# Class-sorted keys, token factors from a diagonal, and LayerNorm sums on VectorE in a macaron block

### What does this kernel compute?

```python
def conformer_conv(u, dw_kernel, dw_bias, ln_gain, ln_bias, w_out):
    a, b = jnp.split(u, 2, axis=-1)
    z = a * jax.nn.sigmoid(b)
    z = depthwise_causal_conv(z, dw_kernel) + dw_bias      # 31 taps
    mu = jnp.mean(z, axis=-1, keepdims=True)
    var = jnp.mean(jnp.square(z - mu), axis=-1, keepdims=True)
    z = (z - mu) * lax.rsqrt(var + EPS) * ln_gain + ln_bias
    return jax.nn.silu(z) @ w_out

# attention: three groups of four heads of 128, (window, dilation) = (128, 1), (512, 4), (2048, 16)
# query t attends to t - dilation * j, j = 0 .. window / dilation, with a bias -slope * dilation * j
# groups are merged by their softmax denominators; q, k, v come from RMSNorm(x) @ w_in
```

### Which lines change?

The token columns that serve as keys and values of dilation 4 and 16 are taken with strides 2 and 4, so that each residue class is one block; the turned queries are stored sorted by class. Each class of queries is scored against its own keys alone, and a row of scores has 768 columns where it had 1,280. The distance table is laid out to match, and the output is put back in order when it is rounded. The token factors (1/rms per token, on partitions) come from a product of the row factors with the identity, summed along the row, on VectorE. The channel sums of LayerNorm are added on VectorE down to one tile, and TensorE multiplies that one tile. The first mean stands two gate slabs earlier in TensorE's queue, and 18 of the convolution's steps are made ahead of the keys.

```diff
-KEYS = sum(hi - lo for lo, hi in SPAN)
+SCORED = (3 * P, 2 * P, P)
+KEYS = sum(SCORED)
+CLASSES = 4
+IN_CLASS = P // CLASSES
+CLASS_ORDER = (0, 2, 1, 3)
+VALUE_COLUMNS = (tuple(slice(NEAR + b * P, NEAR + (b + 1) * P) for b in range(3)),
+                 (slice(P, OWN, 2), slice(P + 1, OWN, 2), slice(OWN, OWN + P)),
+                 tuple(slice(c, 4 * P, CLASSES) for c in CLASS_ORDER))
...
@@ value_slab @@
-                        t = slice(SPAN[g][0] + b * P, SPAN[g][0] + (b + 1) * P)
+                        t = VALUE_COLUMNS[g][b]
...
@@ TensorE, ahead of the convolution inputs @@
-            statistics(1, lambda h: bank(4 + h)[:, 0:PART])
-            for b, t in enumerate(TOKEN_BLOCKS):
-                end = pe.matmul(bank(4)[:, PART + b:PART + b + 1], acc[:, t:t + P], mean_ones[:, 0:1],
-                                start=True, stop=True)
-            end.then_inc(mean_ready, 1)
+            statistics(1, lambda h: bank(4 + h)[:, 0:PART]).then_inc(mean_ready, 1)
...
-            def channel_mean(done):
-                src = y if done is y_mean_ready else y_square
-                for i in range(KT):
-                    end = pe.matmul(bank(LN_BANK)[:, 0:P], mean_ones, src[:, i, :], start=(i == 0), stop=(i == KT - 1))
-                end.then_inc(done, 1)
+            def channel_mean(n, done):
+                pe.wait_ge(y_summed, n)
+                pe.matmul(bank(LN_BANK)[:, 0:P], mean_ones, ln_rstd[:, :], start=True, stop=True).then_inc(done, 1)
...
@@ scores @@
-                for g in range(GROUPS):
-                    end = pe.matmul(bank(SCORE_BANKS[m][g])[:, 0:BLOCKS[g] * P], q_t[g][:, m, :], k_t[g][:, m, :],
-                                    start=True, stop=True)
-                    end.then_inc(scores_ready, 1)
+                near, middle, far = (bank(b) for b in SCORE_BANKS[m])
+                pe.matmul(near[:, 0:3 * P], q_t[0][:, m, :], k_t[0][:, m, :], start=True, stop=True).then_inc(scores_ready, 1)
+                for c in range(2):
+                    rows = cols(c, 2 * IN_CLASS)
+                    pe.matmul(middle[rows, 0:P], q_t[1][:, m, rows], k_t[1][:, m, c:2 * P:2], start=True, stop=True)
+                pe.matmul(middle[:, P:2 * P], q_t[1][:, m, :], k_t[1][:, m, 2 * P:3 * P], start=True, stop=True).then_inc(
+                    scores_ready, 1)
+                for n, c in enumerate(CLASS_ORDER):
+                    rows = cols(n, IN_CLASS)
+                    end = pe.matmul(far[rows, 0:P], q_t[2][:, m, rows], k_t[2][:, m, c:4 * P:CLASSES], start=True, stop=True)
+                end.then_inc(scores_ready, 1)
...
@@ attend @@
-                for g in range(GROUPS):
-                    for b in range(BLOCKS[g]):
-                        end = pe.matmul(bank(WEIGHT_BANKS[m][0])[:, 0:P], v_tok[g][:, b, cols(m)], p_t[:, cols(n)],
-                                        start=(n == 0), stop=(n == KEYS // P - 1))
-                        n += 1
+                for b in range(3):
+                    pe.matmul(dst[:, 0:P], v_tok[0][:, b, cols(m)], p_t[:, cols(b)], start=(b == 0), stop=False)
+                for c in range(2):
+                    rows = cols(c, 2 * IN_CLASS)
+                    pe.matmul(dst[:, rows], v_tok[1][:, c, cols(m)], p_t[:, cols(3)][:, rows], start=False, stop=False)
+                for n in range(CLASSES):
+                    rows = cols(n, IN_CLASS)
+                    pe.matmul(dst[:, rows], v_tok[2][:, n, cols(m)], p_t[:, cols(5)][:, rows], start=False, stop=False)
+                pe.matmul(dst[:, 0:P], v_tok[1][:, 2, cols(m)], p_t[:, cols(4)], start=False, stop=True).then_inc(o_ready, 1)
...
@@ TensorE's order @@
             scores(3)
+            channel_mean(1, y_mean_ready)
             gate_slabs(0, 6, 8)
-            pe.wait_ge(conv_step, CONV_STEPS)
-            pe.wait_ge(p_t_made, 6)
-            channel_mean(y_mean_ready)
             attend(1)
             turn_weights(2)
             gate_slabs(1, 0, 2)
-            pe.wait_ge(y_squared, 1)
-            channel_mean(y_var_ready)
+            channel_mean(2, y_var_ready)
...
@@ ScalarE @@
-            a.activation(tok_rstd[:, :], bank(4)[:, PART:PART + len(TOKEN_BLOCKS)], ACT.Sqrt,
-                         bias=eps[:, :]).then_inc(rooted, 1)
...
-                for n in range(3):
+                for n in range(2):
                     width = min(512, KEYS - 512 * n)
-                    act.wait_ge(p_turned, 3 * m + n + 1)
+                    act.wait_ge(p_turned, 2 * m + n + 1)
...
@@ VectorE @@
+            def token_factor(b):
+                if b:
+                    dve.wait_ge(token_made, b)
+                v.scalar_tensor_tensor(ln_rstd[:, :], rstd[:, TOKEN_BLOCKS[b]], 1.0, ident, ALU.mult, ALU.mult,
+                                       accum_out=tok_rstd[:, b:b + 1]).then_inc(token_made, 1)
...
+            def add_pair(q):
+                dve.wait_ge(conv_step, 2 * TAPS * q)
+                if q > 2:
+                    dve.wait_ge(pairs_added, q - 2)
+                v.tensor_tensor(y_pairs[:, 0:2], y[:, 0:2] if q == 2 else y_pairs[:, 0:2], y[:, 2 * q - 2:2 * q],
+                                ALU.add).then_inc(pairs_added, 1)
+                if q == 4:
+                    dve.wait_ge(pairs_added, 3)
+                    v.tensor_tensor(ln_rstd[:, :], y_pairs[:, 0], y_pairs[:, 1], ALU.add).then_inc(y_summed, 1)
...
-            at_slab(S_Q[2] + 3)
+            for g in range(GROUPS):
+                at_slab(S_Q[g] + 3)
+                conv_steps(6)
...
             v.tensor_tensor(y_square[:, :, :], y[:, :, :], y[:, :, :], ALU.mult).then_inc(y_squared, 1)
+            dve.wait_ge(y_squared, 1)
+            v.tensor_tensor(y_square[:, 0:4], y_square[:, 0:4], y_square[:, 4:8], ALU.add).then_inc(squares_added, 1)
+            dve.wait_ge(squares_added, 1)
+            v.tensor_tensor(y_square[:, 0:2], y_square[:, 0:2], y_square[:, 2:4], ALU.add).then_inc(squares_added, 1)
+            dve.wait_ge(squares_added, 2)
+            v.tensor_tensor(ln_rstd[:, :], y_square[:, 0], y_square[:, 1], ALU.add).then_inc(y_summed, 1)
```

More of the change, by code:

```diff
@@ L53 @@
 BLOCKS = tuple((hi - lo) // P for lo, hi in SPAN)
-KEYS = sum(hi - lo for lo, hi in SPAN)
[L55 to L59, removed]
+SCORED = (3 * P, 2 * P, P)
+KEYS = sum(SCORED)
+KEY_AT = (0, 3 * P, 5 * P, KEYS)
+CLASSES = 4
+IN_CLASS = P // CLASSES
+CLASS_ORDER = (0, 2, 1, 3)
+OLDER = slice(P, OWN)
+VALUE_COLUMNS = (tuple(slice(NEAR + b * P, NEAR + (b + 1) * P) for b in range(3)),
+                 (slice(P, OWN, 2), slice(P + 1, OWN, 2), slice(OWN, OWN + P)),
+                 tuple(slice(c, 4 * P, CLASSES) for c in CLASS_ORDER))
+TOKEN_BLOCKS = VALUE_COLUMNS[2] + VALUE_COLUMNS[1] + VALUE_COLUMNS[0]
+FIRST_BLOCK = (7, 4, 0)
+OWN_BLOCK = 6
+TOKEN_FROM = (0, 0, 0, 2, 3, 4, 5, 7, 10)
 CHUNKS = (4, 4, 3, 3, 4, 4)
@@ L233, in build_block @@
         eps = alloc("eps", [P, 1])
-        scores_odd = alloc("scores_odd", [P, KEYS])
-        rstd = scores_odd[:, 0:TOKENS]
-        gain_row = scores_odd[:, 0:D_MODEL]
+        scores_and_gain = alloc("scores_and_gain", [P, D_MODEL])
+        scores_odd = scores_and_gain[:, 0:KEYS]
+        rstd = scores_and_gain[:, 0:TOKENS]
+        gain_row = scores_and_gain[:, 0:D_MODEL]
         f2 = raw[:, 2 * STAGE - 2:2 * STAGE, :]
@@ L256, in build_block @@
             p_t = alloc("p_t", [P, KEYS], F32, attention)
+            alloc("p_place", [P, 4 * P], F32, attention)
             gates = alloc("gates", [P, 2, D_MODEL], F32, attention)
@@ L263, in build_block @@
             late_raw = alloc("late_raw", [P, 2, 2 * SLAB], F32, attention)
-            alloc("attention_rest", [P, 2 * KT * TOKENS - KEYS - 2 * D_MODEL - 2 * SLOTS * P - 2 * KT * P - 4 * SLAB], F32,
+            alloc("attention_rest", [P, 2 * KT * TOKENS - KEYS - 4 * P - 2 * D_MODEL - 2 * SLOTS * P - 2 * KT * P - 4 * SLAB], F32,
                   attention)
@@ L271, in build_block @@
         with ExitStack() as values:
-            alloc("values_place", [P, KEYS + 2 * D_MODEL + 2 * SLOTS * P + 2 * KT * P + 4 * SLAB + 768], F32, values)
+            alloc("values_place", [P, 2 * KT * TOKENS], F32, values)
             value_raw = alloc("value_raw", [P, 2, 2 * SLAB], F32, values)
@@ L313, in build_block @@
             scores_even = alloc("scores_even", [P, KEYS], F32, mixer)
+            y_pairs = alloc("y_pairs", [P, 4, P], F32, mixer)
             s_buf = (scores_even, scores_odd)
@@ L327, in build_block @@
             sq_row = alloc("sq_row", [P, 512], F32, last)
-            alloc("ln_place", [P, KT * 2 * CONV_EACH + KEYS + P - 3 * D_MODEL - 512], F32, last)
+            alloc("ln_place", [P, KT * 2 * CONV_EACH + KEYS + 5 * P - 3 * D_MODEL - 512], F32, last)
             key_raw = alloc("key_raw", [P, 3, 2 * SLAB], F32, last)
@@ L403, in build_block @@
         y_mean_ready, y_centred, y_squared = sem("y_mean_ready"), sem("y_centred"), sem("y_squared")
```

(82 more changed lines are left out.)

### Where does the old version spend its time?

The page is one execution under the profiler, slowest core; times in us unless marked ns, Lnnn a source line. Parts: engine busy times, 40 slices in busy tenths (PEclk is TensorE's granted clock), DMA queues, the critical chain, the costliest instruction groups (busy, mean ns, idle before and its releaser), DMA issues.

```text
span 844.7 us, 12426 instructions; the slowest of 8 cores (841.3 to 844.7 us)
## 1 busy us (share of the span) xinstructions
PE 834.6 (99%) x4942; PEld 788.5 (93%) x4942; DVE 673.0 (80%) x988; ACT 395.7 (47%) x492; POOL 27.3 (3%) x23
## 2 busy tenths in 40 slices
PE   8999999999999999999999999999999999999997
PEld 7999999999999999999999989988997888988886
DVE  4889987756677677775776976967999997999997
ACT  5534343413323324431443344465224579788885
POOL 0000000000000000000000431100000000000000
PEclk9999999999999999999999999999999999999999
DMA  8320231411322322151115124458332399999992
GB/s 243 109 99 1 100 88 63 150 50 50 100 64 87 100 63 88 50 151 50 50 54 196 51 100 181 151 201 253 114 130 100 122 310 312 300 344 342 345 331 87
DMA packets 21225, 122.07 MB, mean 145 GB/s; under 512 B 2480, under 2 KB 2864, under 8 KB 9392
## 3 DMA queue, kind: packets, MB, share of 16 engines
q1 hardware_dynamic: 20016, 118.57, 41.9%
q10 hardware_dynamic: 1008, 2.19, 0.8%
q0 software_dynamic: 144, 0.52, 0.3%
HBM read 120.74 MB, written 0.52 MB: 144 GB/s over the span
## 4 chain that ended last, share of the span: by engine, by line
PE 91%; DVE 4%; ACT 2%; DMA 1%; issue 1%; SPq 0%; DVEq 0%; ACTq 0%
PE ps L594 11%; PE ps L596 11%; PE ps L595 11%; PE ps L682 10%; PE ps L685 9%; PE ps L686 9%; PE ps L628 9%; PE ps L624 8%; PE ps L626 8%; DVE w_lo L1463 2%; DMA raw<-w_slabs 1%; PE ps L875 1%; PE ps L900 1%; ACT w_hi L1145 1%; PE ps L890 0%
## 5 line engine op out<-in xcount | busy, mean ns | idle before, releaser
L1131 ACT ACTIVATE w_hi<-raw 128x1024 fp32r<-128x1024 f32 (+2 forms) x112 | 101.1, 908 | 158.9 <-PE ps L682 62.7
L1454 DVE TENSOR_TENSOR w_lo<-raw,w_hi 128x1024 fp32r<-128x1024 f32 (+2 forms) x112 | 115.7, 1039 | 45.4 <-ACT w_hi L1131 44.7
L1145 ACT ACTIVATE w_hi<-raw 128x1024 fp32r<-128x1024 f32 x88 | 92.2, 1057 | 81.6 <-PE ps L594 77.5
L1463 DVE TENSOR_TENSOR w_lo<-raw,w_hi 128x1024 fp32r<-128x1024 f32 x88 | 107.7, 1237 | 19.8 <-ACT w_hi L1145 19.0
L624 PE MATMUL ps<-f_hi,w_hi 128*128 128x352 f32 x352 | 112.2, 321 | 0.0
L626 PE MATMUL ps<-f_lo,w_hi 128*128 128x352 f32 x352 | 112.1, 321 | 0.0
L682 PE MATMUL ps<-h_hi,w_hi 128*128 128x352 f32 x288 | 92.7, 322 | 0.0
L685 PE MATMUL ps<-h_lo,w_hi 128*128 128x352 f32 x288 | 92.6, 322 | 0.0
L686 PE MATMUL ps<-h_hi,w_lo 128*128 128x352 f32 x288 | 92.5, 321 | 0.0
L628 PE MATMUL ps<-f_hi,w_lo 128*128 128x352 f32 x352 | 85.0, 323 | 0.0
L594 PE MATMUL ps<-h_hi,w_hi 128*128 128x288 f32 (+2 forms) x224 | 71.7, 320 | 0.0
(11 more groups left out here) (224 smaller groups left out, 1771.5 us busy)
## 6 DMA issues: line engine op xcount, KB each, us to landing
raw<-w_slabs SPq DMA_DIRECT2D x59, 1024.0 KB, 5.5
raw<-w_slabs SPq DMA_DIRECT2D x18, 768.0 KB, 6.5
key_raw<-w_slabs SPq DMA_DIRECT2D x12, 1024.0 KB, 21.1
late_raw<-w_slabs SPq DMA_DIRECT2D x10, 1024.0 KB, 19.7
last_raw<-w_slabs SPq DMA_DIRECT2D x6, 1024.0 KB, 26.3
raw<-w_slabs SPq DMA_DIRECT2D x20, 256.0 KB, 5.1
later_raw<-w_slabs SPq DMA_DIRECT2D x3, 1024.0 KB, 22.2
value_raw<-w_slabs SPq DMA_DIRECT2D x2, 1024.0 KB, 14.6
```

The source lines that it names most:

```text
L1131: a.activation(ringed(w_hi, first, n, wide), staged(d, at, n, wide), ACT.Copy).then_inc(granule_rounded, n)
L1454: v.tensor_tensor(ringed(w_lo, first, n, wide), staged(d, at, n, wide), ringed(w_hi, first, n, wide).bitcast(F32), ALU.subtract).then_inc( ...
L1463: v.tensor_tensor(ring_slab(w_lo, s), raw_slab(s), ring_slab(w_hi, s).bitcast(F32), ALU.subtract).then_inc(slab_split, 1)
```

### How long did it take before?

| what | value |
|---|---|
| time, median of 3 (lowest to highest) | 847.17 us (847.16 to 862.38) |
| the profiled execution's own time | 846.68 us |
| its span (slowest core; fastest core) | 844.7 us (841.3) |
| PE, PEld busy | 834.6 us (99%), 788.5 us (93%) |
| DVE, ACT busy | 673.0 us (80%), 395.7 us (47%) |
| mean granted TensorE clock per core | 0.996 to 1.000 |
| HBM read | 120.74 MB, 144 GB/s over the span |
| chain that ended last, by engine | PE 91%, DVE 4%, ACT 2%, DMA 1% |

### What did the forecast say?

The prediction took TensorE, busy 99% of the span, as the bound. Its terms summed to 6.6 us, of which about 4.5 us would arrive given full DMA engines: 842.7 us, range 839.8 to 846.8 us.

### Faster or slower?

The kernel needs nearly the same time, 0.46% more.

| what | value |
|---|---|
| time, median of 6 (lowest to highest) | 851.16 us (850.5 to 908.31) |
| the kernel before, in the same comparison, median of 6 | 862.04 us (847.16 to 863.12) |
| ratio of the undisturbed executions | 1.0046, 95% interval 1.0033 to 1.006 |
| the profiled execution's own time; its span | 851.45 us; 849.7 us |

The change makes the kernel slower, by about 4 us. The medians of all executions mislead here: in some executions of either kernel the cores of one die run at a lower clock and the time is longer; the ratio leaves these out.

A forecast was written before the change was run, and what follows sets the result against it.

The forecast's parts named there:

- The work removed from TensorE: On TensorE's queue: token factors, channel means, transposes and narrow value products together taken off, 6.6 us.
- the token factors: On TensorE: their fourteen passes go, 1.46 us, ahead of the stretch where the DMA engines are full.
- the two channel means: On TensorE: each sums eight tiles in 1.78 us and keeps one, 0.22 us; 3.1 us saved for both.
- a slot's transposes: On TensorE: transposes fall from ten to six per slot, saving 0.44 us each time, 1.75 us over four.
- The scores: On TensorE: as many columns streamed as before (2.15 us), in eight matmuls for three, so nothing counted.
- the value products: On TensorE: 1,280 columns fall to 768, still ten matmuls; at most 0.1 us per slot, 0.3 us in all.
- The argument about narrow products: Value products: a 128-column pass takes 0.111 us, a single-column one 0.104, so six narrow ones save at most 0.1 us per slot.
- What would take part of the gain away: DMA engines full from 675 us; savings behind that must fit the slack after the last load, estimated 2 to 3 us.
- count nothing for VectorE: VectorE sheds about 512 columns per slot and takes tile adds and ten diagonal products in idle time; no cost counted.
- The way to slower: Strided columns as weights and in scores hold TensorE up: 10% on about 100 us, some 852 us; over 2% slower, 0.02.

### Why was the prediction wrong?

The prediction was 842.7 us, a gain of 4.5; the changed kernel took 851.2, 0.46% slower than before.

- **The step that failed, and the main cause.** The prediction priced only what the change takes away or adds and put the products that it does not touch at nothing, without a reason. They cost more than all that was saved. The change grew one small tile from 28 to 40 bytes and shrank another by 1,024, which moved most of TensorE's operands by 992 bytes, and the untouched products became slower. Against the same program with the operands put back at their old addresses, the mean distance between their starts rose from 229.5 to 233.7 ns with 512 columns streamed, from 173.6 to 176.5 with 384 and from 159.6 to 160.8 with 352. Over 864, 206 and 2,970 such products on a core that is 3.6 + 0.6 + 3.6 = 7.8 us. With nothing but 992 unused bytes that put the tiles back the kernel took 843.28 us in place of 851.16, which is 0.9962 of the kernel before (0.9946 to 0.9977) in place of 1.0046. In the other direction, the kernel before with nothing but 32 unused bytes took 853.82 us, 1.0085 (1.0061 to 1.0109). With the same 32 bytes ahead of only half of the tiles, the products that read a moved tile were slow (161.3 ns where it had been 159.5, with 352 columns) and those that read an unmoved one were not (159.0 in both). So the place of the operands is the cause, shown both ways; why an address costs stays open.
- **The work removed from TensorE, summed to 6.6 us.** The sizes of what was removed were right: the token factors gave 1.4 of 1.46 us, the two channel means 3.1, and a slot's transposes 0.44 where TensorE did not wait behind them. Two small terms were off. The scores, counted at nothing, cost 0.07 us more in each of four slots, and the value products gave none of their 0.3 us.
- **The argument about narrow products** (six narrow ones save at most 0.1 us each time, as a pass of one column costs nearly as much as one of 128) held: no gain came from 512 fewer columns per slot.
- **What would take part of the gain away.** The prediction expected about 2 us to be lost to DMA engines that are full from 675 us. With the tiles put back the kernel gained 3.3 us, so 3.3 us of the 6.6 were lost, but elsewhere. From the first transpose of the residual to the end the two kernels take 103.8 and 103.7 us, so the full DMA engines took nothing from TensorE: their busy share falls to 0.60 at 824 to 826 us where it fell to 0.56 at 826 to 828, so the loads ended earlier with the kernel. About 1.1 us went to the strided values, 0.3 to the scores, 0.3 to the value products and 1.9 to waits for ScalarE and VectorE, 3.6 in all by this reading. The transposes of the first slot gave nothing, as the scores behind them then waited 0.4 us for ScalarE, which still scaled and wrote the values. Those of the last slot took 0.66 us longer and not 0.44 less, as they waited for LayerNorm's square root, which stands behind the new adds and weight splits. One transpose of the mixed result waited 0.4 us longer, behind VectorE. That is read from starts and waits, not tested by a kernel of its own. The second step that failed was thus to count nothing for VectorE because it has idle time: it was busy 168 of the last 185 us of the kernel before, and in the kernel with the tiles put back 34.0 of the 34.5 us from 701.5 us on.
- **The way to slower** that it named, strided columns as weights, gave 852 us. That this is near the measured time is luck: it was priced at 10% of 100 us, and with the tiles put back it cost 1.1 us in the values and 0.3 in the scores.

The Trainium skill, in "SBUF — State Buffer" (Door 1: The DMA port swizzle) and in "Advanced Engine Details and Errata" (SBUF Cachelines), states lines of 16 bytes and that two hits on a line are needed for full rate. The weight loads nearly agree: stride 2 in fp32, two elements to a line, took about 193 ns against 188 contiguous, and stride 4, one element to a line, took 310. By that rule alone a move by 32, 128 or 992 bytes, all multiples of 16, would be free; here each made the products with 512 columns slower, by 4 to 6 ns, and the measurement decides.

### What carries over to other kernels?

A change of a small tile's size moves every tile allocated behind it, and on a kernel that TensorE fills to 99% this alone moved the time by up to 8 us of 847, more than twice the 3.3 us that the change itself was worth. So after any edit of the allocations compare the spacing of products that the edit does not touch. If it moved, give the tiles their old addresses with a pad before judging the edit, and treat the pad as a parameter worth trying by itself. Price work taken from a full engine only up to the point where the next chain of the same stage takes over, and find that chain by adding up the other engines in that stage, not over the span.

### What did the runs show of the hardware that was not expected?

- TensorE's rate of fp32r products depends on where its operands lie in SBUF. The loss is the same on all cores: the second block's down products, whose weights were moved by 32 bytes, went from 227.4 to 233.1 ns (233.0 to 233.1 on each core), and the first block's, whose streamed tile was moved by 32, from 159.5 to 161.3. Convolution inputs (2 x 144 columns streamed from a moved tile) stayed at 133.3 ns in every kernel.
- The dependence follows the tile read, since moving half of the tiles slowed their products alone. It is no simple rule of alignment: 128 bytes cost too. Nor is it the address modulo 1,024: the keys' streamed tile at 92,576 and at 93,600 differs by just 1,024, and keys took 176.5 ns at the first, in the changed kernel, and 173.4 at the second, in the kernel before. Nor is a moved tile always slower: with the same tile of the second block's up products as weights, 512 columns went from 229.4 to 233.2 ns, but 256 columns from 119.6 to 118.6 when it was moved by 32 bytes and to 115.4 when it was moved by 128. Which bits matter, and whether the weights' address, the stream's or their distance counts, stays open.
- Matmuls whose weights are 32 columns for different rows of the result overlap. In the scores the first passes of four such matmuls (128 columns streamed, fp32) start 7 ns apart and the second passes follow 0.2 us behind, 0.57 us for all eight, where one matmul with 128 columns of weights takes 0.22 for its two. The four stand for one matmul with 512 columns streamed, which took 0.86. Yet a slot's scores as a whole cost 0.07 us more by the starts of the slab products around them.
